# A table sigmoid for the decay queries, and another order for the small loads of the first slabs

## The chip, the cores and the metric

The kernel runs on the 8 cores of one Trainium2 chip, each with its own part of the tokens and all with the same weights. Each core has a tensor engine (PE), a vector engine (DVE), a scalar engine (ACT), GpSimd (POOL) and SyncE (SP), which run their own instruction streams and meet at semaphores. SP and POOL issue the DMA transfers, which share 16 DMA engines in each core. The metric is the device time of the slowest core in microseconds.

## The reference

The reference computes one decoder layer for 256 prompt tokens and 8 x 4 sampled tokens: a mixer with two groups of heads, a projection, and a gated feed-forward block. What the change touches is the head group with decayed state (HGRN2) and the norm ahead of it:

```python
u = rms_norm(x, norm_g) @ w_in
qa, fa, ia, ga, qb, kb, vb = jnp.split(u, SPLIT_POINTS, axis=-1)
z = fa.astype(jnp.float32)
log_f = jnp.logaddexp(log_lb, jnp.log1p(-lb) + jax.nn.log_sigmoid(z))
ka = (1.0 - lb) * jax.nn.sigmoid(-z)
qa = jax.nn.silu(qa.astype(jnp.float32))
```

`qa` are the decay queries (8 heads of 128, so 1024 columns), `lb` the lower bounds of the decay, made of an input. The rms_norm needs the sum of squares of each token of x. The other group is a sliding-window attention with a softmax and a bias by distance.

## The kernel before

All weights of the layer stream through each core as 192 slabs of 128 x 2048 f32, 1 MB each, in one written-out order. `raw` has five slots for them, and from slab 36 on up to three more (`raw_more`). A slab goes through four steps. SP loads it into a slot once the low half of the slab that had the slot is done (`load`, L400). ACT copies it to `wh` as a rounded high half (`high`, L554). DVE subtracts that from the slab and so makes the low half `wl` (`low`, L847). PE multiplies the stationary tokens with the high half, then with the low half (first pass and second pass). `wh` and `wl` have three slots each, freed by PE.

All other work is written between the slabs by hand: on each engine a function `at(i)` (on PE `before(i)`) holds what comes ahead of that engine's step for slab i. So an engine that waits inside `at(i)` holds back its step of slab i and all later slabs. Slabs 0 to 7 are the decay inputs f (two blocks of 512 columns, each for two tiles of tokens a and b, 24 products of PE a slab), 8 to 15 take keys and values in turn with attention queries, 32 to 39 are partly the decay queries, and so on; the feed-forward block begins at slab 60.

These pieces of the code come up in the prediction:

- Natural x (`n_a`, `n_b`, 1 MB for each tile, in two transfers) is loaded by SP (L421). ACT squares it with a sum in `at(7)` and `at(8)` (L593). DVE adds the sums, and PE's `square_sums` (L1279), one tiny product with the identity in `const`, moves the sums of the last 40 tokens of tile b to the rows where they are needed. DVE then takes the mean square (L870), ACT the root, DVE the reciprocals, and ACT the sigmoids of f (L576, L577) in `at(9)` and `at(10)`.
- The lower bounds are written by POOL to a scratch row in memory and read back to all 128 partitions (L475, two transfers of 512 KB, `one_lb` and `floor_lb`). DVE uses them in `at(11)` (L961).
- The line of biases by distance is one product of PE ahead of slab 5; ACT copies it in `at(6)` (L587). POOL writes it to memory and spreads it to rows, behind its wait for `square_sums`; SP reads the rows behind slabs 17 to 20.
- The decay queries come in two halves of 512 columns. For each, DVE adds two partial sums (L865). ACT then takes exp(-q) in `at(33)` and `at(39)` (L804), and DVE makes q / (1 + exp(-q)) of it in `at(34)` and `at(39)`:

```python
e = parts[0:OWN, 2 + j, :]
link(nc.vector.tensor_scalar(e, e, 1.0, E_MAX, ALU.add, ALU.min))
link(nc.vector.reciprocal(e, e))
```

followed by the product with q (L900). `link` makes the next instruction of the engine wait for this one.
- Around these steps, slabs 34 to 46 carry the ten level steps of the decay products: PE makes sums (L1318), ACT the exponential (L713), DVE the product (L1051), PE turns it (L1388), ACT copies it (L719), PE multiplies (L1400), DVE masks (L1064, L1073).

ACT evaluates its functions by tables of which one set is loaded at a time. The build puts an ACT_TABLE_LOAD in front of a function that the loaded set lacks; copies and squares never needed one here.

## Time and profile before

| | |
|---|---|
| time, 3 runs | median 710.82 us, 710.25 to 721.42 |
| the profiled execution's own time | 703.56 us |
| its span on the slowest core (core 5) | 701.5 us; the other cores 695.5 to 701.4 |
| PE, DVE, ACT, POOL busy | 82%, 81%, 66%, 3% of the span |
| DMA | 213.40 MB, mean 304 GB/s |
| granted clock of PE, mean | 0.956 |

The busy shares are means over stages with different limits: no engine is busy throughout, and the 16 DMA engines are not either in the first 300 us. What a change in one stage is worth is read from the waits in that stage. The profiled execution is 7.3 us shorter than the median of the timed runs. All rows shown are of core 5.

### The profile page before, as it was taken

What the parts mean: (1) busy time and instruction counts of PE and PEld (TensorE: products, weight loads), DVE (VectorE), ACT (ScalarE), POOL (GpSimd) and SP (SyncE); (2) the same over time, 40 slices, a digit from 0 to 9 for tenths busy, and PEclk for the clock granted to TensorE, in tenths of its full rate; (3) what the DMA queues carried; (4) which work ended last, traced back from release to release, by engine and by line L of the source; (5) the groups of instructions that cost most, each with busy time, mean ns of one, the idle gap of its engine ahead of it and who ended that gap; (6) DMA issues with size and microseconds to landing.
All of it is one profiled execution on the core that took longest, in us unless ns stands there. A gap on an engine that the chain in (4) does not pass through costs nothing.

```text
span 701.5 us, 6586 instructions; the slowest of 8 cores (695.5 to 701.5 us)
## 1 busy us (share of the span) xinstructions
PE 575.5 (82%) x2392; PEld 372.1 (53%) x2392; DVE 566.8 (81%) x442; ACT 461.4 (66%) x407; POOL 19.8 (3%) x37
## 2 busy tenths in 40 slices
PE   9898899999689799797898877767677669877675
PEld 7676566776457466454565444434344426444443
DVE  5733899686997968999999888888888856877777
ACT  3637776674566757777776566767767737666665
POOL 1301000000001000000000000000000000000000
PEclk9999999999899999999999989999999958999999
DMA  7999768978987696999999999999999996999995
GB/s 216 319 319 312 232 234 253 355 247 258 310 259 238 225 308 198 328 347 340 358 319 333 323 331 338 344 353 342 333 339 348 347 334 217 327 344 354 349 335 203
DMA packets 34504, 213.40 MB, mean 304 GB/s; under 512 B 5773, under 2 KB 6477, under 8 KB 9976
## 3 DMA queue, kind: packets, MB, share of 16 engines
q1 hardware_dynamic: 32744, 207.23, 87.9%
q0 software_dynamic: 1728, 5.76, 2.9%
q8 instruction: 19, 0.31, 0.2%
q14 instruction: 13, 0.11, 0.1%
HBM read 210.97 MB, written 2.90 MB: 305 GB/s over the span
## 4 chain that ended last, share of the span: by engine, by line
DMA 29%; DVE 24%; PE 21%; ACT 10%; issue 6%; DVEq 0%; ACTq 0%
DMA raw<-in_weights 29%; DVE wl L847 17%; ACT wh L554 7%; PE bank L1230 4%; PE bank L1245 4%; PE bank L1242 3%; PE bank L1234 2%; PE bank L1253 1%; PE bank L1256 1%; PE bank L1449 1%; PE bank L1298 1%; DVE parts L899 1%; DVE reg_s L1126 1%; PE bank L1272 1%; PE bank L1422 1%
## 5 line engine op out<-in xcount | busy, mean ns | idle before, releaser
L847 DVE TENSOR_TENSOR wl<-raw,wh 128x2048 fp32r<-128x2048 f32 x150 | 341.2, 2281 | 94.6 <-ACT wh L554 89.6
L554 ACT ACTIVATE wh<-raw 128x2048 fp32r<-128x2048 f32 (+1 forms) x149 | 282.0, 1901 | 103.7 <-DMA raw<-in_weights 77.7
L1245 PE MATMUL bank<-wl,own_s 128*104 128x512 f32 x448 | 135.9, 427 | 67.7 <-DVE wl L847 66.7
L1245 PEld LDWEIGHTS bank<-wl,own_s 128*104 128x104 f32 x448 | 72.7, 178 | 127.3 <-DVE wl L847 107.5
L1242 PE MATMUL bank<-wh,own_s 128*104 128x512 f32 x448 | 134.0, 423 | 4.1 <-ACT wh L554 4.0
L847 DVE TENSOR_TENSOR wl<-raw_more,wh 128x2048 fp32r<-128x2048 f32 x43 | 97.7, 2285 | 12.5 <-ACT wh L554 12.2
L554 ACT ACTIVATE wh<-raw_more 128x2048 fp32r<-128x2048 f32 x43 | 81.9, 1911 | 31.6 <-DMA raw_more<-in_weights 22.5
L1242 PEld LDWEIGHTS bank<-wh,own_s 128*104 128x104 f32 x448 | 76.6, 178 | 37.8 <-ACT wh L554 8.5
L1230 PE MATMUL bank<-wh,reg_x 128*128 128x512 f32 (+1 forms) x320 | 78.3, 397 | 3.0 <-ACT wh L554 3.0
L1256 PE MATMUL bank<-wl,reg_x 128*104 128x512 f32 x176 | 52.5, 421 | 24.0 <-DVE wl L847 23.4
L1230 PEld LDWEIGHTS bank<-wh,reg_x 128*128 128x128 f32 (+1 forms) x320 | 58.2, 184 | 20.2 <-issue 3.4
L1253 PE MATMUL bank<-wh,reg_x 128*104 128x512 f32 x176 | 51.2, 414 | 6.0 <-DVE ga L865 5.7
L1256 PEld LDWEIGHTS bank<-wl,reg_x 128*104 128x104 f32 x176 | 28.2, 175 | 46.4 <-DVE wl L847 38.6
L1234 PE MATMUL bank<-wl,reg_x 128*128 128x512 f32 (+1 forms) x160 | 39.8, 391 | 1.2 <-DVE wl L847 1.2
L1253 PEld LDWEIGHTS bank<-wh,reg_x 128*104 128x104 f32 x176 | 29.9, 176 | 19.7 <-DVE ga L865 6.1
L1234 PEld LDWEIGHTS bank<-wl,reg_x 128*128 128x128 f32 (+1 forms) x160 | 28.8, 180 | 9.1 <-DVE wl L847 1.7
L1272 PE MATMUL bank<-wl,reg_x 128*104 128x512 f32 x64 | 18.3, 407 | 8.3 <-DVE wl L847 8.3
L567 ACT ACTIVATE parts<-bank 40x512 f32<-40x512 f32 x28 | 16.5, 590 | 10.7 <-PE bank L1245 10.4
L1267 PE MATMUL bank<-wh,reg_x 128*104 128x512 f32 x64 | 17.8, 399 | 1.0 <-ACT wh L554 0.7
L1272 PEld LDWEIGHTS bank<-wl,reg_x 128*104 128x104 f32 x64 | 9.9, 168 | 15.7 <-DVE wl L847 13.1
L713 ACT ACTIVATE qb<-bank 104x512 f32<-104x512 f32 x10 | 6.0, 602 | 17.2 <-PE bank L1318 17.2
L1485 PE MATMUL bank<-sums 128*64 128x512 f32 x53 | 13.5, 393 | 0.0
(280 smaller groups left out, 411.7 us busy)
## 6 DMA issues: line engine op xcount, KB each, us to landing
raw<-in_weights SPq DMA_DIRECT2D x148, 1024.0 KB, 13.7
raw_more<-in_weights SPq DMA_DIRECT2D x43, 1024.0 KB, 13.7
reg_h<-in_x_a SPq DMA_DIRECT2D x4, 256.0 KB, 8.9
raw<-in_weights SPq DMA_DIRECT2D x4, 256.0 KB, 8.4
reg_h<-in_x_b SPq DMA_DIRECT2D x4, 256.0 KB, 9.4
reg_s<-in_state_in POOLq DMA_DIRECT2D x2, 512.0 KB, 9.8
sample_state<-reg_s POOLq DMA_DIRECT2D x2, 512.0 KB, 10.5
qa<-in_n_a SPq DMA_DIRECT2D x1, 512.0 KB, 20.9
```

The lines of the kernel that those rows point to most:

```text
L554: nc.scalar.activation(wh[:, i % WH, cols], raw_of(i)[:, cols], ACT.Copy).then_inc(high_done, 1)
L567: nc.scalar.activation(parts[0:OWN, n % 2, :], bank[b][LOW:STAT, :], ACT.Copy).then_inc(s["lo_done"], 1)
L847: tt(wl[:, i % WL, cols], raw_of(i)[:, cols], wh[:, i % WH, cols].bitcast(F32), ALU.subtract).then_inc(low_done, 1)
L1230: mm(out[t], x[t][:, 4 * q + k, rows[t]], hi[:, k, :], start=(q == 0 and k == 0 and x is xh), stop=False)
L1234: ins = mm(out[t], xh[t][:, 4 * q + k, rows[t]], lo[:, k, :], start=False, stop=(q == 3 and k == 3))
L1242: mm(bank[b][0:STAT, :], own_s[:, slot[4 * q + k], :], hi[:, k, :], start=(q == 0 and k == 0), stop=False)
L1245: ins = mm(bank[b][0:STAT, :], own_s[:, slot[4 * q + k], :], lo[:, k, :], start=False, stop=(q == 3 and k == 3))
L1253: mm(bank[n][0:STAT, :], stat, hi[:, n, :], start=first, stop=False)
L1256: ins = mm(bank[n][0:STAT, :], stat, lo[:, n, :], start=False, stop=False)
L1267: mm(bank[n][0:STAT, :], stat[:, 4 * half + k, :], hi[:, k, :], start=False, stop=False)
L1272: ins = mm(bank[n][0:STAT, :], stat[:, 4 * half + k, :], lo[:, k, :], start=False, stop=(half == 1 and k == 3))
L1485: mm(bank[b][0:LOW, :], sums01[:, 0:LOW], sums01[:, 0:BLK], start=True, stop=True)
```

## The change

Three things, on three queues.

First, the decay queries' sigmoid is taken by ACT's table in place of exp: ACT computes sigmoid(q) directly (L802 of the new kernel), and DVE loses the tensor_scalar and the reciprocal.

Second, SP loads natural x of both tiles behind slab 7 (before: tile a behind slab 5, tile b behind slab 6) and `const` behind slab 8 (before: slab 7). On PE `square_sums` moves from the front of slab 7 to the front of slab 8, and on ACT the copy of the bias line from slab 6 to slab 8.

Third, POOL issues the loads of the lower bounds' rows once seven low halves are done, behind its fills of own_s and of the biases (before: ahead of these, once x is split).

```diff
@@ SP
-                t = i - 5
-                if t in (0, 1):
+                for t in range(2 if i == 7 else 0):
                     for half in range(2):
                         sp.dma_start(x_nat[t][half], (n_a, n_b)[t][:, 1024 * half:1024 * half + 1024])\
                             .then_inc(s[f"nat_in{t}"], 16)
-                if i == 7:
+                if i == 8:
                     sp.dma_start(const[:, :], c_all).then_inc(s["const_in"], 16)
@@ POOL
             pool.wait_ge(s["xl_done"], 8)
-            pool.wait_ge(s["lb_out"], 16)
-            for n, to in enumerate((one_lb, floor_lb)):
-                pool.dma_start(to, bass.AP(lb_rows.tensor, 1024 * n, [[0, P], [1, 1024]])).then_inc(s["lb_in"], 16)
             pool.wait_ge(s["dry_done"], 1)
...
             nc.gpsimd.memset(s_bias, NEG).then_inc(s["bias_set"], 1)
 
+            pool.wait_ge(low_done, 7)
+            pool.wait_ge(s["lb_out"], 16)
+            for n, to in enumerate((one_lb, floor_lb)):
+                pool.dma_start(to, bass.AP(lb_rows.tensor, 1024 * n, [[0, P], [1, 1024]])).then_inc(s["lb_in"], 16)
             pool.wait_ge(s["ssq_done"], 1)
@@ ACT
-                if i == 6:
+                if i == 8:
                     act.wait_ge(s["line_done"], 1)
...
             def silu(n, j, to):
 
-                if n == 0:
-                    act.wait_ge(s["sum_done"], 3 + j)
-                    nc.scalar.activation(parts[0:OWN, 2 + j, :], to[0:OWN, BLK * j:BLK * j + BLK], ACT.Exp, scale=nrs[0:OWN, 0:1])\
-                        .then_inc(s["sig_done"], 1)
-                    return
                 act.wait_ge(s["sum_done"], 3 + n + j)
                 nc.scalar.activation(parts[0:OWN, 2 + j, :], to[0:OWN, BLK * j:BLK * j + BLK], ACT.Sigmoid, scale=rs[0:OWN, 0:1])\
                     .then_inc(s["sig_done"], 1)
@@ DVE
                 dve.wait_ge(s["sig_done"], n + j + 1)
-                if n == 0:
-                    e = parts[0:OWN, 2 + j, :]
-                    link(nc.vector.tensor_scalar(e, e, 1.0, E_MAX, ALU.add, ALU.min))
-                    link(nc.vector.reciprocal(e, e))
@@ PE
-                if i == 7:
+                if i == 8:
                     square_sums()
```

SP's queue of transfers from slab 3 on, before; `qa`, `qb`, `ga` and `reg_s` are where natural x goes:

```order
L400 DMA raw<-in_weights 128x2048 x3
L421 DMA qa<-in_n_a 128x1024
L421 DMA qb<-in_n_a 128x1024
L400 DMA raw<-in_weights 128x2048
L421 DMA ga<-in_n_b 128x1024
L421 DMA reg_s<-in_n_b 128x1024
L400 DMA raw<-in_weights 128x2048
L424 DMA const<-in_c_all 128x843
```

The same queue after, where lines have moved up by one or two (its first row begins at slab 3 too):

```order
L399 DMA raw<-in_weights 128x2048 x5
L419 DMA qa<-in_n_a 128x1024
L419 DMA qb<-in_n_a 128x1024
L419 DMA ga<-in_n_b 128x1024
L419 DMA reg_s<-in_n_b 128x1024
L399 DMA raw<-in_weights 128x2048
L422 DMA const<-in_c_all 128x843
```

Slabs 6 and 7 now stand ahead of the four transfers of natural x, and slab 8 ahead of the constants.

ACT at the two halves of the decay queries (L804), before. First the half in `at(33)`, with the softmax of `at(34)` behind it, then the one in `at(39)`, between the copies of the turned softmax and level 4:

```order
L554 ACTIVATE wh<-raw 128x2048
L804 ACTIVATE parts<-qa,nrs 40x512
L554 ACTIVATE wh<-raw 128x2048
L671 ACTIVATE ast<-ast 128x5
...
L682 ACTIVATE ga<-bank 40x128
L804 ACTIVATE parts<-qa,nrs 40x512
L713 ACTIVATE qb<-bank 104x512
L719 ACTIVATE lv_t<-bank 128x416
L554 ACTIVATE wh<-raw_more 128x2048
```

The same two places on ACT after:

```order
L553 ACTIVATE wh<-raw 128x2048
L802 ACT_TABLE_LOAD
L802 ACTIVATE parts<-qa,rs 40x512
L553 ACTIVATE wh<-raw 128x2048
L670 ACT_TABLE_LOAD
L670 ACTIVATE ast<-ast 128x5
...
L681 ACTIVATE ga<-bank 40x128
L802 ACT_TABLE_LOAD
L802 ACTIVATE parts<-qa,rs 40x512
L712 ACT_TABLE_LOAD
L712 ACTIVATE qb<-bank 104x512
L718 ACTIVATE lv_t<-bank 128x416
```

Four table loads are new, one ahead of each sigmoid and one ahead of the next exponential.

## Rows read from the trace of the kernel before

**Rows 1.** Page, part 4: chain that ended last, shares by engine.

```profile
DMA 29%; DVE 24%; PE 21%; ACT 10%; issue 6%; DVEq 0%; ACTq 0%
```

**Rows 2.** Chain of waits in order of time: start, length, engine and line.

```profile
390.87 22.04 DMA raw<-in_weights
```

**Rows 3.** Windows: busy of PE, PEld, DVE, ACT, POOL; clock, DMA share, GB/s.

```profile
265.00:270.00 5.00, 5.00 (x28) 3.22 (x27) 5.00 (x3) 3.21 (x4) 0.00 (x0) 1.00 0.00 2
300.00:400.00 100.00, 84.84 (x348) 54.09 (x347) 95.64 (x84) 73.34 (x55) 2.68 (x3) 0.95 1.00 338
```

**Rows 4.** Timeline, ACT, slabs 6, 7: start, length, operation, [idle before, releaser].

```profile
47.49 1.92 ACT L554 ACTIVATE wh<-raw 128x2048 fp32r<-128x2048 f32 x1 [3.54 <-DMA raw<-in_weights]
53.77 1.92 ACT L554 ACTIVATE wh<-raw 128x2048 fp32r<-128x2048 f32 x1 [2.29 <-DMA raw<-in_weights]
```

**Rows 5.** Timeline, PE, both passes of slab 6 and the start of slab 7.

```profile
49.46 3.92 PE L1230 MATMUL bank<-wh,reg_x 128*128 128x512 f32 x16 [0.25 <-ACT wh L554]
53.22 1.98 PE L1234 MATMUL bank<-wl,reg_x 128*128 128x512 f32 x8
58.20 0.29 PE L1279 MATMUL bank<-ssum,const 128*40 128x1 f32 x2 [3.01 <-DVE ssum L946]
58.42 5.28 PE L1230 MATMUL bank<-wh,reg_x 128*128 128x512 f32 x16
```

**Rows 6.** Timeline, one issue; then DMA issues: KB, us from issue to landing.

```profile
16.53 0.62 SPq L421 DMA_DIRECT2D qb<-in_n_a  x1
...
qb<-in_n_a SPq DMA_DIRECT2D x1, 512.0 KB, 26.5
reg_h<-lb_rows POOLq DMA_DIRECT2D x1, 512.0 KB, 15.7
```

**Rows 7.** Timeline, the chain behind square_sums: mean square, slab 9's copy, first f.

```profile
63.40 0.14 DVE L870 TENSOR_SCALAR rs<-bank 40x1 f32<-40x1 f32 x1
67.98 1.93 ACT L554 ACTIVATE wh<-raw 128x2048 fp32r<-128x2048 f32 x1
76.33 1.22 DVE L961 TENSOR_TENSOR reg_h<-reg_h,reg_l 128x1024 f32<-128x1024 f32 x1
```

**Rows 8.** Timeline at slab 34, first half of the queries; last row a window.

```profile
172.75 0.21 ACT L671 ACTIVATE ast<-ast 128x5 f32<-128x5 f32 x1 [7.02 <-DVE ast L918]
174.83 0.41 DVE L898 TENSOR_SCALAR parts<-parts 40x512 f32<-40x512 f32 x1
175.04 1.90 ACT L554 ACTIVATE wh<-raw 128x2048 fp32r<-128x2048 f32 x1
175.28 3.35 DVE L899 RECIPROCAL parts<-parts 40x512 f32<-40x512 f32 x1
180.87 2.29 DVE L847 TENSOR_TENSOR wl<-raw,wh 128x2048 fp32r<-128x2048 f32 x1
183.21 2.04 PE L1245 MATMUL bank<-wl,own_s 128*104 128x512 f32 x4 [4.82 <-DVE wl L847]
...
175.00:185.00 10.00, 5.18 (x19) 3.63 (x18) 9.76 (x11) 4.92 (x6) 0.41 (x1) 0.79 0.84 294
```

**Rows 9.** Timeline at slab 39, second half of the queries.

```profile
197.65 0.73 ACT L804 ACTIVATE parts<-qa,nrs 40x512 f32<-40x512 f32 x1
199.27 3.34 DVE L899 RECIPROCAL parts<-parts 40x512 f32<-40x512 f32 x1
204.75 2.29 DVE L847 TENSOR_TENSOR wl<-raw_more,wh 128x2048 fp32r<-128x2048 f32 x1
204.86 0.73 PE L1400 MATMUL bank<-lv_t 128*40 128x40 f32 x8 [2.29 <-DVE kv_b L1073]
207.35 1.45 PE L1245 MATMUL bank<-wl,own_s 128*104 128x512 f32 x4
```

**Rows 10.** Timeline, ACT: a table load and the ACTIVATE behind it.

```profile
228.00 1.28 ACT L808 ACT_TABLE_LOAD   x1
229.30 0.72 ACT L808 ACTIVATE parts<-ga,rs 40x512 f32<-40x512 f32 x1
```

More of the change, by code:

```diff
@@ L54 @@
 NEG = -1e30
-E_MAX = 1e38
 LB_FLOOR = 1e-20
@@ L361, in layer_kernel @@
             ss2_done ms2_done rt2_done rstd2 gsig gs_done inner_done inner_t inh_done inl_done y_done y_sent
-            dry_set dry_done pool_outs seq_dve seq_act seq_pool""".split()
+            dry_set dry_done pool_outs seq_dve seq_act""".split()
         s = {n: ctx.enter_context(nc.semaphore(n)) for n in names}
```

## The prediction

> **What bounds the kernel now.** I read first the chain of work that ended last: no resource holds it throughout [rows 1]. In order of time it runs through DVE, ACT and PE, and from 390.87 us on in long stretches through the transfers of weight slabs [rows 2]. The windows then say whether time won early reaches the end. From 265 to 270 us the DMA engines stand still (share 0.00, 2 GB/s), because every raw slot is full and SP waits for a low half; from 300 to 400 us their share is 1.00 at 338 GB/s [rows 3]. So the last 430 us are a stream of fixed length that starts when the engines release slots at about 268 us. What the engines win before that point starts this stream earlier and should come out in full at the end; a gain behind it would be lost. All three edits lie before it. The reader is to ask of each edit one thing: does it shorten the engines' path to 268 us?
>
> **The loads behind slabs 7 and 8, and what moves with them.** Before, natural x for tile a stands ahead of slab 6, and for tile b ahead of slab 7. ACT therefore gets slab 6 at 47.49 us and slab 7 at 53.77 us, both after waits for DMA [rows 4]. The squares of tile b come behind that, and PE has to have their sum in front of slab 7: it ends slab 6 at 53.22 + 1.98 = 55.20 us and stands 3.01 us until the tiny square_sums product at 58.20 us. It then takes 5.28 us for the 16 products of slab 7's first pass [rows 5], where slab 6 took 3.92.
>
> After, slabs 6 and 7 precede 2 MB of natural x, and square_sums stands ahead of slab 8. When do they land? SP's queue brings the same 4 MB in another order, so each piece has at the latest the time of the piece whose place it takes: slab 6 that of tile a, of which the last part landed at 16.53 + 26.5 = 43.0 us [rows 6]; slab 7 that of slab 6, 47.5 us; tile a that of tile b, halfway to the next row, some 50.6 us; tile b that of slab 7, 53.8 us [rows 4]. The constants follow at 3.1 us for each MB (2 MB from 47.49 to 53.77 us), behind slab 8: 58.3 us. The lower bounds' rows, 1 MB that was under way among the first of these, has left, so the true times should be up to 3 us earlier. ACT now has to square tile a (some 2 us) before it copies slab 7 (1.9 us): the high half is ready by 54.6 us, and PE wants it at 55.2. Tile b's squares end by 57 us, the constants land by 58.3, and PE wants both at 60. So PE runs slabs 6 and 7 without a stop: 55.20 us and one more slab at slab 6's 5.74 us (53.22 - 49.46 + 1.98 [rows 5]) make 60.9 us by ends, or 60.3 by starts, since successive passes overlap by 0.2 to 0.3 us. The cover is thin on paper, 0.6 us, and some 3 us more if the rows' leaving helps.
>
> That saves less than PE's wait, because another wait is next: DVE's mean square of the band needs square_sums, and ACT's square root, the reciprocals and the sigmoids follow it. DVE had this step at 63.40 us, since the low half of slab 8 stood in front of it [rows 7]. After, it comes 0.4 us behind square_sums, at 60.7 to 61.3 us, so the chain behind it starts **2.4 us** earlier (2.1 to 2.7). Slab 8 on PE, with as many products as slab 6 and so some 5.7 us, covers most of this chain and of the copy of slab 9 behind it (63.40 to 67.98 us and 1.93 us [rows 7]); both move alike. What follows (f, its logarithms, up to the decay sums) is one chain on DVE and ACT and moves as a whole. Lower bound: 0, if the chain from 76 us waits for something else. Upper: 3.0 us of wait and 5.28 - 3.92 us of slow products, 4.4. I take 2.4, which is nearest to the row that comes next.
>
> The lower bounds' rows are issued by POOL once slab 6's low half is done: with slab 6 in at 43 us that is 47 us at the latest. They took 15.7 us to land [rows 6]; that is 63 us, and DVE wants them at 76.33 - 2.4 = 74 us [rows 7]. Cost nothing, with 11 us of cover. POOL's other steps: the fill of own_s comes earlier; the mask pad, the bias line, its rows and the gains of heads stand behind square_sums and come 2 to 3 us later, at 61 us; SP asks for the rows of biases only behind slab 17's load, whose slot slab 12's low half frees, and that stands on DVE behind the f of 76.33 us [rows 7] and more: over 15 us for two transfers of under 0.4 MB, where one of 0.5 MB took 15.7 beside the slabs. The copy of the bias line moves from ACT's slab 6 to 8, where it no longer holds two high halves behind PE's slab 4; only slab 8 needs it. Nothing.
>
> **The sigmoid, first half of the queries.** DVE loses two instructions for each half: a tensor_scalar (0.41 us) and a reciprocal of 40x512, which takes 3.35 us, and 3.34 us for the other half [rows 8, 9]. At slab 34 both lie on the path: the low half of slab 34 waits for them until 180.87 us, and PE, with its high pass done, stands 4.82 us until 183.21 us; over these 10 us its granted clock is 0.79, part of the time at the lower of its two levels, and its four products take 2.04 us [rows 8]. Without them the low half could start at 180.87 - 0.45 - 3.38 = 177.0 us; the high half that it needs is done at 175.04 + 1.90 = 176.94 us. So 3.8 us go there. The chain of DVE stays closed to slab 38 (its masks, products and low halves follow one another), and about **3.65 us** arrive there.
>
> What is added: four table loads on ACT, two round each sigmoid, at 1.28 us each [rows 10]. The first pair costs nothing. The load for the sigmoid has no wait in front of it and runs while ACT waits for the block sum and then for PE; the one for the exponentials runs in the 7.02 us that ACT waits for the shifts of the softmax [rows 8].
>
> **The second half** is different: there ACT has no such wait. Before, its exponential starts at 197.65 us with no idle time in front of it [rows 9]. Moved up by 3.65 us, ACT comes to the place at 194.0 us, loads (195.3), takes the sigmoid (196.0), loads again (197.3), takes level 4's exponential (197.9) and copies (198.3), and slab 39's high half ends at 200.2 us. The low half then runs to 202.6 us, where it ran to 207.04 before. That is 4.45 us, so that of 3.8 us of work removed only 0.8 come out; 2.56 us of loads and an ACT that becomes the bound take the rest. PE gains a little more: its idle stretch ahead of 204.86 us, 2.29 us, is gone, and with it the slow products of slab 39. Its low pass ends at 203.7 us in place of 207.35 + 1.45 = 208.80 us [rows 9]. Behind it the chain of waits stays with PE for the next slabs. So the sigmoid brings **5.1 us**. Bounds: 3.6 (nothing from the second half, no clock) to 3.65 + 3.8 + 2 for the clock (half of 2.04 at slab 34, as much at 39) = 9.4, if ACT turned out to be ahead there.
>
> The Trainium skill ("ScalarE: Activation LUTs", What ACT_TABLE_LOAD costs) gives 1283 ns for the load and some 1380 ns more for a drain at every switch; in its Rules for kernel authors it advises to do all work of one table set before changing it, which speaks against this edit. Here the ACTIVATE behind a load starts 0.02 us after it [rows 10], so this trace shows the first number and not the second. By the skill's figures, as an estimate, the four loads would be 10.6 us in place of 5.1.
>
> **The sum**, against the profiled execution's own 703.56 us: 703.56 - 2.4 - 5.1 = 696.1 us. The three timed runs have a median of 710.82 us, 7.3 us above the profiled one; I carry the difference over: 710.82 - 7.5 = **703.3 us**.
>
> **Rivals.**
> 1. The second half pays in full: ACT is early enough to hide both loads, and PE keeps its clock. 2.4 + 9.4 = 11.8 us, 699.0 us. For it: the granted clock of 0.79 [rows 8]. Against it: ACT has no idle time ahead of the second exponential [rows 9]. 0.15.
> 2. Only the sigmoid counts: the early chain waits for something else (natural x, or the bounds' rows), and its 2.4 us are nil. 705.7 us. 0.13.
> 3. A table switch holds ACT for twice its row. Then slab 39's high half ends 2.56 us later, the low half at 205.2 us, PE's pass at 206.2, and the sigmoid brings 2.6 us: 705.8 us. Against it: the 0.02 us of [rows 10]. 0.07. The drain of the Trainium skill's page, above, would be such a hold.
> 4. The stream is the bound earlier than I read, and swallows most: about 709.5 us. Against it: the standstill at 265 us. 0.10.
> 5. Slower: natural x, now behind slab 7, blocks ACT. ACT is in order, so slab 7's high half, slab 8's and the root queue behind tile a. If tile a lands at T, slab 7 starts on PE at T + 4 and DVE's mean square comes at T + 4 + 5.74 + 0.4; that is later than 63.40 us from T = 53.3 us, and it eats the sigmoid's 5.1 us too from T = 58.4. At 61 us, 10 us past my bound, the kernel takes 713 us. Against it: the order of the queue, which puts 50.6 us as the bound. 0.06.
>
> **Numbers.** The forecast keeps 0.49, with its own range of 701 to 705.5 us. The 8 in 10 reach from rival 1, with the two upper bounds met in part, to rival 4: 697 to 709.5 us. Two per cent, about what a measurement of this kernel can tell from no change, are 14.2 us: faster than 696.6 us would want both upper bounds at once, 0.07; slower by as much wants rival 5 and more, 0.02; within 2%, 0.91.
>
> **What would show it.** Right: square_sums near 61 us with no idle PE before it, slab 8 near 61; PE's wait for slab 34's low half about 1 us and no low clock behind it; the second sigmoid framed by two loads with ACT busy throughout; the standstill of the DMA ending near 260 us in place of 268. Wrong: ACT waiting for natural x past 51 us; a wait for the bounds' rows at f; a gap beside a table load; the standstill gone or later while the early stages are shorter.

## The result, and the profile after

The kernel went from 710.54 us (median of 4 runs, 709.41 to 721.42) to 703.87 us (median of 4 runs, 700.98 to 723.87). The ratio is 0.9893 [0.9861, 0.9925]: 1.07% of 710.54 us, or 7.6 us [5.3, 9.9], where 7.5 were forecast. The ratios leave out disturbed runs, such as the longest ones of these two ranges.

The profiled execution of the changed kernel does not show this at its end: its own time is 702.9 us (span 700.6), only 0.7 us below that of before. That difference is not one of like with like: the 703.56 us of before lie below each of its four timed runs, the 702.9 us are one of the timed runs of the changed kernel. So I compare places in the trace instead. The place is the end of DVE's low half of a slab, as a median of the eight cores. At slab 42 it was 224.36 us before and is 217.39 us after, at slab 90 it was 381.95 and is 374.53: 7.0 and 7.4 us earlier. In this one execution the lead then falls to 2.7 us at the last slab. In a second profile of the same kernel, on another chip, it does not (9.2 us at slab 90, 9.0 at the end, against the same trace of before). The end of a single execution scatters by several microseconds; the places up to slab 90 agree to within 2 us between these two profiles.

All rows below are of core 6, the slowest here; those of before are of core 5. PE at slabs 6, 7 and 8, beside [rows 5]:

```profile
49.51 3.79 PE L1220 MATMUL bank<-wh,reg_x 128*128 128x512 f32 x16
53.14 1.98 PE L1224 MATMUL bank<-wl,reg_x 128*128 128x512 f32 x8
54.95 3.79 PE L1220 MATMUL bank<-wh,reg_x 128*128 128x512 f32 x16
58.58 1.98 PE L1224 MATMUL bank<-wl,reg_x 128*128 128x512 f32 x8
60.48 0.24 PE L1269 MATMUL bank<-ssum,const 128*40 128x1 f32 x2
60.65 1.66 PE L1220 MATMUL bank<-wh,reg_x 128*128 128x512 f32 x6
```

No bracket stands on these lines: PE waits for nothing, and the 3.01 us ahead of `square_sums` are gone, and with them the slow 5.28 us behind it. ACT, at the natural x and slabs 7 and 8, beside [rows 4]:

```profile
47.43 1.06 ACT L592 ACTIVATE qa<-qa 128x1024 f32<-128x1024 f32 x1 [5.99 <-DMA qb<-in_n_a]
49.53 1.90 ACT L553 ACTIVATE wh<-raw 128x2048 fp32r<-128x2048 f32 x1
56.62 1.92 ACT L553 ACTIVATE wh<-raw 128x2048 fp32r<-128x2048 f32 x1 [2.53 <-DMA raw<-in_weights]
```

SP's issues of the last piece of natural x and of the constants, and what they took to land, beside [rows 6]:

```profile
30.44 0.51 SPq L419 DMA_DIRECT2D reg_s<-in_n_b  x1
...
35.04 0.74 SPq L422 DMA_DIRECT2D const<-in_c_all  x1
```

```profile
reg_s<-in_n_b SPq DMA_DIRECT2D x1, 512.0 KB, 21.4
...
const<-in_c_all SPq DMA_DIRECT2D x1, 421.5 KB, 24.1
```

Tile a lands by 47.43 us (bound of the prediction: 50.6), tile b at 30.44 + 21.4 = 51.8 (53.8), the constants at 59.1 us, behind their bound of 58.3 and 1.3 us ahead of PE. DVE, beside [rows 7]:

```profile
60.84 0.14 DVE L864 TENSOR_SCALAR rs<-bank 40x1 f32<-40x1 f32 x1
...
73.78 1.22 DVE L951 TENSOR_TENSOR reg_h<-reg_h,reg_l 128x1024 f32<-128x1024 f32 x1
```

From the slowest core of before to the slowest core here, the mean square comes 2.56 us earlier (the forecast was 60.7 to 61.3 us), and so does the first f (2.55). Core by core the mean square moves by 0.6 us (core 6) to 4.0 us (core 7), and the median from 62.58 to 60.72 us. Now slab 34, the first half of the queries, beside [rows 8], first the timeline of ACT, DVE and PE, then the window:

```profile
158.47 1.28 ACT L802 ACT_TABLE_LOAD   x1
159.77 0.73 ACT L802 ACTIVATE parts<-qa,rs 40x512 f32<-40x512 f32 x1
...
163.17 1.28 ACT L670 ACT_TABLE_LOAD   x1
170.21 0.21 ACT L670 ACTIVATE ast<-ast 128x5 f32<-128x5 f32 x1 [5.76 <-DVE ast L908]
...
172.29 0.74 DVE L890 SCALAR_TENSOR_TENSOR qa<-qa,rs,parts 40x512 f32<-40x512 f32 x1
...
174.53 2.29 DVE L841 TENSOR_TENSOR wl<-raw,wh 128x2048 fp32r<-128x2048 f32 x1
...
177.15 1.09 PE L1235 MATMUL bank<-wl,own_s 128*104 128x512 f32 x4
```

```profile
175.00:185.00 10.00, 7.59 (x34) 4.91 (x33) 9.89 (x11) 7.55 (x8) 0.41 (x1) 1.00 0.89 275
260.00:265.00 5.00, 5.00 (x28) 3.20 (x27) 4.94 (x3) 3.21 (x4) 0.00 (x0) 1.00 0.16 28
265.00:270.00 5.00, 4.66 (x20) 2.94 (x19) 4.97 (x5) 1.76 (x2) 0.00 (x0) 1.00 1.00 362
```

The low half starts 6.34 us earlier, PE no longer waits for it, its four products take 1.09 us in place of 2.04, and the clock of the same window is 1.00 in place of 0.79. The second table load ends at 164.45 us, 5.76 us before ACT is wanted. The last two rows show that the standstill of the transfers has moved up by about one window [rows 3]: in steps of 1 us they restart at 270 us before and at 264 us here. The prediction had 268 and 260 us, so the move is 6 us and not 8.

The second half, at slab 39, on ACT, DVE and PE, beside [rows 9]:

```profile
191.58 1.28 ACT L802 ACT_TABLE_LOAD   x1
192.88 0.72 ACT L802 ACTIVATE parts<-qa,rs 40x512 f32<-40x512 f32 x1
193.62 1.28 ACT L712 ACT_TABLE_LOAD   x1
193.63 0.74 DVE L890 SCALAR_TENSOR_TENSOR qa<-qa,rs,parts 40x512 f32<-40x512 f32 x1 [1.01 <-ACT parts L802]
194.91 0.60 ACT L712 ACTIVATE qb<-bank 104x512 f32<-104x512 f32 x1
...
195.54 0.69 DVE L1041 TENSOR_TENSOR reg_h<-qa,qb 104x512 f32<-104x512 f32 x1 [1.16 <-ACT qb L712]
...
195.80 1.91 ACT L553 ACTIVATE wh<-raw_more 128x2048 fp32r<-128x2048 f32 x1
...
197.85 2.29 DVE L841 TENSOR_TENSOR wl<-raw_more,wh 128x2048 fp32r<-128x2048 f32 x1 [0.90 <-ACT wh L553]
...
200.19 1.17 PE L1235 MATMUL bank<-wl,own_s 128*104 128x512 f32 x4 [1.25 <-DVE wl L841]
```

ACT runs from 191.58 to 197.71 us without a stop, and DVE waits for it three times (1.01, 1.16, 0.90 us). So ACT is the bound here, as the prediction had it. PE's part came out on three cores only: there slab 39's four products of the low pass take 1.17 us, on the five others 1.91 to 2.04, against 1.45 to 1.92 before. Last, the chain that ended last, its shares and three of its long pieces, beside [rows 1, 2]:

```profile
DMA 33%; DVE 21%; PE 20%; ACT 10%; issue 7%; DVEq 0%; ACTq 0%
```

```profile
352.18 18.92 DMA raw<-in_weights
...
375.46 23.39 DMA raw<-in_weights
...
403.22 18.10 DMA raw<-in_weights
```

### The profile page after: what moved, and what is told of

Same layout as the page of the kernel before. It is cut to its first block, busy times and chain, and to the rows that moved or that the text cites. A ratio compares the mean times of both kernels' runs of the same rounds, so it can differ in the third digit from the quotient of the medians.

```text
span 700.6 us, 6587 instructions; the slowest of 8 cores (693.1 to 700.6 us)
## 1 busy us (share of the span) xinstructions
PE 575.0 (82%) x2392; PEld 371.4 (53%) x2392; DVE 559.0 (80%) x438; ACT 467.0 (67%) x411; POOL 17.9 (3%) x37
## 3 DMA queue, kind: packets, MB, share of 16 engines
q0 software_dynamic: 1728, 5.76, 3.1%
## 4 chain that ended last, share of the span: by engine, by line
DMA 33%; DVE 21%; PE 20%; ACT 10%; issue 7%; DVEq 0%; ACTq 0%
DMA raw<-in_weights 33%; DVE wl L841 16%; ACT wh L553 7%; PE bank L1220 4%; PE bank L1235 3%; PE bank L1224 2%; PE bank L1232 2%; PE bank L1246 1%; PE bank L1243 1%; PE bank L1439 1%; PE bank L1288 1%; PE bank L1262 1%; PE bank L1412 1%; PE bank L1257 0%; PE bank L1475 0%
## 5 line engine op out<-in xcount | busy, mean ns | idle before, releaser
L1235 PE MATMUL bank<-wl,own_s 128*104 128x512 f32 x448 | 134.3, 423 | 71.2 <-DVE wl L841 70.2
L1232 PE MATMUL bank<-wh,own_s 128*104 128x512 f32 x448 | 132.3, 419 | 4.9 <-ACT wh L553 4.9
L1232 PEld LDWEIGHTS bank<-wh,own_s 128*104 128x104 f32 x448 | 74.9, 175 | 39.0 <-ACT wh L553 8.3
L1246 PE MATMUL bank<-wl,reg_x 128*104 128x512 f32 x176 | 54.6, 435 | 21.5 <-DVE wl L841 20.9
L1243 PE MATMUL bank<-wh,reg_x 128*104 128x512 f32 x176 | 53.1, 426 | 7.7 <-DVE ga L859 5.7
L1243 PEld LDWEIGHTS bank<-wh,reg_x 128*104 128x104 f32 x176 | 30.5, 180 | 22.4 <-DVE ga L859 6.1
L1262 PE MATMUL bank<-wl,reg_x 128*104 128x512 f32 x64 | 18.3, 407 | 9.8 <-DVE wl L841 9.8
L1257 PE MATMUL bank<-wh,reg_x 128*104 128x512 f32 x64 | 17.7, 399 | 0.3 <-DVE reg_x L1100 0.3
L1257 PEld LDWEIGHTS bank<-wh,reg_x 128*104 128x104 f32 x64 | 10.3, 168 | 5.0 <-DVE reg_x L1100 0.8
```

What stands on the lines that cost most here:

```text
L1232: mm(bank[b][0:STAT, :], own_s[:, slot[4 * q + k], :], hi[:, k, :], start=(q == 0 and k == 0), stop=False)
L1235: ins = mm(bank[b][0:STAT, :], own_s[:, slot[4 * q + k], :], lo[:, k, :], start=False, stop=(q == 3 and k == 3))
L1243: mm(bank[n][0:STAT, :], stat, hi[:, n, :], start=first, stop=False)
L1246: ins = mm(bank[n][0:STAT, :], stat, lo[:, n, :], start=False, stop=False)
L1257: mm(bank[n][0:STAT, :], stat[:, 4 * half + k, :], hi[:, k, :], start=False, stop=False)
L1262: ins = mm(bank[n][0:STAT, :], stat[:, 4 * half + k, :], lo[:, k, :], start=False, stop=(half == 1 and k == 3))
```

## The experiments

They ran on four other chips: e1_loads to e4_tanh on one, a_again, d44, d64 and e8_root on the second, d120, e7_bounds and e9_both on the third, e10_order on the fourth. The kernel before was timed beside them on each, with medians of 703.2 to 704.2 us, so ratios are compared, not times. The table gives places in the profiled execution of each kernel: the start of the first f, and the end of DVE's low half of four slabs, in us, medians of the eight cores. The kernel before was profiled once, ahead of the prediction, so places of different lines can be of different chips; how long a step takes within one execution is the safer reading. The diffs are extracts.

| kernel | first f | slab 34 | slab 42 | slab 90 | last slab | ratio to before |
|---|---|---|---|---|---|---|
| before | 75.53 | 182.35 | 224.36 | 381.95 | 694.94 | 1 |
| changed | 73.66 | 176.86 | 217.39 | 374.53 | 692.21 | 0.9893 [0.9861, 0.9925] |
| a_again | 73.29 | 176.29 | 215.92 | 372.70 | 685.96 | 0.9881 [0.9845, 0.9917] |
| e1_loads | 72.89 | 179.89 | 221.55 | 378.55 | 691.35 | 0.9983 [0.9966, 0.9999] |
| e2_sigmoid | 74.18 | 177.38 | 217.58 | 374.18 | 686.27 | 0.9918 [0.9885, 0.9951] |
| e3_half | 73.41 | 176.42 | 218.39 | 375.01 | 688.38 | 0.9926 [0.9908, 0.9945] |
| e4_tanh | 73.19 | 176.71 | 213.64 | 371.09 | 682.78 | 0.9875 [0.9856, 0.9894] |
| d44 | 73.12 | 176.30 | 216.88 | 379.65 | 692.65 | 0.9975 [0.9955, 0.9996] |
| d64 | 73.42 | 176.46 | 216.23 | 380.84 | 692.33 | 0.9984 [0.9962, 1.0007] |
| d120 | 73.23 | 176.35 | 215.84 | 372.19 | 685.59 | 0.9902 [0.9880, 0.9925] |
| e7_bounds | 74.24 | 177.27 | 216.85 | 373.92 | 686.84 | 0.9906 [0.9880, 0.9932] |
| e10_order | 72.25 | 176.42 | 215.97 | 372.53 | 687.22 | 0.9873 [0.9845, 0.9902] |
| e8_root | 70.99 | 174.30 | 214.90 | 371.71 | 684.59 | 0.9896 [0.9849, 0.9944] |
| e9_both | 71.19 | 175.54 | 213.54 | 370.95 | 685.95 | 0.9873 [0.9843, 0.9902] |

**The parts alone.** e1_loads is the changed kernel with the old exponential and reciprocal put back; e2_sigmoid is the kernel before with ACT's branch of the exponential and the two DVE instructions taken out:

```diff
                 dve.wait_ge(s["sig_done"], n + j + 1)
-                if n == 0:
-                    e = parts[0:OWN, 2 + j, :]
-                    link(nc.vector.tensor_scalar(e, e, 1.0, E_MAX, ALU.add, ALU.min))
-                    link(nc.vector.reciprocal(e, e))
```

> The new order of the loads alone, with the exponential and the reciprocal of the kernel before. Landmarks are the ends of DVE's low halves, as medians of the eight cores. My theory (the early chain gains what the mean square gains, the sigmoid the rest, and all of it comes out at the end): the low half of slab 32 ends 1.9 us earlier than before, that of slab 42 still 1.9 us, and the time falls by 2 us, to a ratio of 0.997. The rival (the stream of the weights takes the early gain back): the same 1.9 us at slabs 32 and 42, and a ratio of 1.000. A third reading, that the whole gain comes from the loads: 7 us at slab 42, ratio 0.989.

> The table sigmoid alone, with the loads in their old order. My theory: slab 32 ends as before (within 0.3 us), slab 34 3.7 us earlier, slab 38 3.8, slab 39 4.4, slab 42 5.1 us earlier, and the time falls by 5 us or a little more, ratio 0.992. The rival of the stream: the same at slab 42, ratio 0.998 or above. The rival of the table switch that holds ACT twice as long: slab 38 as above, slab 42 only 2.6 us earlier.

Measured: ratios of 0.9983 and 0.9918. The savings, 0.17% and 0.82%, add to 0.99%; the changed kernel has 1.07% and, in a_again, 1.19%. So the sigmoid carries most of it, and within these intervals nothing is lost between the two. The loads are worth 1.2 us by time, half of the term forecast, with an interval that goes from nothing to 2.4.

> The changed kernel once more, beside the three others of this call and on their chip, so that they can be compared without a change of chip. My theory: ratio 0.990, and the landmarks of its first trace within 1 us of the start's scatter: slab 32 between 160.5 and 161.5 us, slab 50 between 249.5 and 251 us. The reading that its gain was a matter of the first chip: ratio 0.995 or above.

The changed kernel by itself again, as the standard for the places: 695.42 us, 0.9881, so the gain is no matter of the first chip. Slab 32 ends at 160.84 us as expected, slab 50 at 248.83, ahead of the 249.5 to 251 expected.

**The second half.** e3_half gives only the second half its exponential and reciprocal back (`n == 0 and j == 1` in both places). e4_tanh takes the table loads away: the sigmoid of q is (1 + tanh(q/2))/2, at the price of one more tensor_scalar of DVE in each half.

```diff
+                if n == 0:
+                    act.wait_ge(s["sum_done"], 3 + j)
+                    nc.scalar.activation(parts[0:OWN, 2 + j, :], to[0:OWN, BLK * j:BLK * j + BLK], ACT.Tanh, scale=hrs[0:OWN, 0:1])\
+                        .then_inc(s["sig_done"], 1)
+                    return
@@ DVE
+                if n == 0:
+                    e = parts[0:OWN, 2 + j, :]
+                    link(nc.vector.tensor_scalar(e, e, 1.0, None, ALU.add))
```

(`hrs` is half of `rs`, and takes its place in the product with q.)

> The changed kernel with the sigmoid for the first half of the queries only; the second half (slab 39) keeps the exponential, the tensor_scalar and the reciprocal, and so one pair of table loads is gone. My theory, that the two loads round the second sigmoid take back most of what its reciprocal cost: slab 38 ends 5.7 us earlier than before, as in the changed kernel, slab 39 also 5.7 (changed kernel 6.3), slab 42 5.7 to 5.9 (changed kernel 7.0); the time is 1.2 us above the changed kernel's, ratio 0.991. If the second half had paid in full, slab 42 would be only 3.2 us earlier than before and the time 3.8 us above the changed kernel's, ratio 0.995.

> The changed kernel with the same sigmoid written as (1 + tanh(q/2))/2: tanh stands in the table set that the exponentials use, so all four new table loads go, for one tensor_scalar of 40x512 (0.41 us on DVE) in each half. My theory, that the loads at slab 39 are on the path and PE is next behind them: slab 38 ends 0.45 us later than in the changed kernel (5.3 us earlier than before), slab 39 2.2 us earlier than in the changed kernel (8.5 before), slab 42 1.8 us earlier (8.8), the time 1.8 us below the changed kernel's, ratio 0.987. If the loads are hidden, as a rival has it, slabs 38 to 42 are all 0.5 to 0.9 us later than in the changed kernel and the ratio is 0.990 or above.

e3_half: 0.9926; slab 42 is 1.0 us later than in the first profile of the changed kernel and 2.5 later than in a_again. So by the places the second half is worth one to two and a half microseconds, not the 3.8 of the removed work. By time it is 2.3 to 3.2 us (0.9893 and 0.9881 against 0.9926), between the 1.2 and the 3.8 us of the two theories, and the intervals overlap. The step within an execution tells more. From slab 38's low half to slab 39's it takes 8.13 us with the reciprocal (before, e1_loads, e3_half), 7.51 with the table sigmoid (changed, a_again) and 4.75 in e4_tanh: of the 3.8 us taken from DVE 0.6 come out there. e4_tanh: 694.65 us, 0.9875; the low half of slab 39 ends 2.65 us earlier than in a_again, that of slab 42 2.28 us. ACT at slab 39 of e4_tanh, core 1:

```profile
191.94 0.73 ACT L804 ACTIVATE parts<-qa,hrs 40x512 f32<-40x512 f32 x1
192.55 0.60 ACT L713 ACTIVATE qb<-bank 104x512 f32<-104x512 f32 x1
```

The two ACTIVATEs stand next to each other, and the 2 x 1.28 us of loads come out at slab 39, almost one to one. This confirms the working of the second half: removing them pays what the loads had taken. The Trainium skill ("ScalarE: Activation LUTs", Table sets: the hidden batching unit) puts tanh in the set of exp; the trace agrees, since no load stands between them. By time alone e4_tanh can't be told from a_again (0.9875 and 0.9881).

**Where a gain comes out.** Three kernels put 7 us of useless DVE work (four linked reciprocals of 40x256 on a tile of its own) ahead of one low half, 44, 64 or 120 (on core 0 from 223, 295 and 465 us on):

```diff
+                if i == 64:
+                    for _ in range(4):
+                        link(nc.vector.reciprocal(spare[:, :], spare[:, :]))
```

> The changed kernel with about 6.8 us of idle work on DVE (four reciprocals of 40x256 on a scratch tile, in a chain) ahead of its low half of slab 44, that is before the stream of weights has started for good. My theory, that time before the stream comes out in full at the end: slab 50 ends 6 to 6.8 us later than in the changed kernel, the lag stays to the end, and the time is 6 us longer than the changed kernel's in the same call, ratio to before 0.999. The rival, that the stream is the bound by itself and swallows what the engines win or lose: the same lag at slab 50, under 2 us at the end, ratio 0.992.

> The same 6.8 us of work on DVE ahead of its low half of slab 64, that is behind the start of the stream. My theory: at slab 70 the engines lag by 6 us, the slots in reserve take this up, the lag is gone by slab 110 or so, and the time is that of the changed kernel, at most 1.5 us longer, ratio 0.990 to 0.992. The rival, that the engines bound the kernel throughout: the lag stays, the time is 6 us longer, ratio 0.999.

> The changed kernel with the same four linked reciprocals of 40x256 (7 us of DVE) ahead of the low half of slab 120, at about 460 us, where ACT waits for slabs and the DMA share is 1.00. Theory (from about 400 us on the transfers set the pace and several are outstanding at any time, so a stop of DVE is made up): the low half of slab 120 ends 5 to 7 us later than in the changed kernel, that of slab 140 at most 2 us, the end at most 1.5 us; ratio to the kernel before 0.987 to 0.991. Rival (no reserve anywhere: slots come free that much later, the stream shifts as it did behind slabs 44 and 64): 6 us or more stay to the end, ratio 0.996 to 0.999.

d44 is 6.96 us behind a_again at slab 44 and 6.7 at the end. d64 is 7.1 us behind at slab 64, 8.1 from slab 70 to 90, and 6.4 at the end: this contradicts my reading that a stream of fixed length runs from 268 us on, by which it should have been absorbed. The 6.4 are a median of two unlike halves (3.8 us on cores 0 to 3; 7.0 on cores 4 to 7, whose mean granted clock is 0.92 in this execution); by the ratios the loss is 7 us (0.9984 against 0.9881). d120 is 6.26 us behind at slab 120, 0.88 at slab 130 and 0.26 ahead at slab 140: absorbed, and 0.9902 by time. The windows of d64 (core 7), of a_again at the same time (core 2) and of d120 (core 0):

```profile
300.00:305.00 5.00, 0.00 (x0) 0.00 (x0) 4.93 (x4) 0.00 (x0) 0.00 (x0) 0.72 0.50 165
305.00:310.00 5.00, 4.98 (x14) 3.53 (x15) 4.97 (x6) 2.01 (x2) 0.00 (x0) 0.60 0.63 221
```

```profile
300.00:305.00 5.00, 4.44 (x17) 2.77 (x18) 4.97 (x6) 2.49 (x4) 0.00 (x0) 1.00 0.99 326
305.00:310.00 5.00, 3.25 (x12) 1.54 (x11) 2.74 (x3) 4.97 (x5) 0.00 (x0) 1.00 1.00 359
```

```profile
465.00:470.00 5.00, 2.37 (x12) 1.25 (x10) 4.90 (x4) 3.35 (x5) 0.00 (x0) 1.00 0.99 341
470.00:475.00 5.00, 0.97 (x2) 0.71 (x3) 4.96 (x3) 1.47 (x1) 0.00 (x0) 0.69 1.02 342
```

The reader is to look at the last two numbers of a row, DMA share and GB/s. At 295 us the same stop makes the transfers run dry, 0.50 and 0.63 where a_again has 0.99 and 1.00: slots come free later, and there is not enough outstanding to bridge it. That alone is 4.4 us of transfer time lost on this core, and all eight cores show the dip. At 465 us the share stays at 0.99 and above through the stop (0.94 and above on every core), and the loss is made up. So the transfers become the bound somewhere between these two stops. The chain of waits has its first long DMA piece at 390.87 us in before [rows 2], at 352.18 in the changed kernel; no stop was tried there. A share of 1.00 at 300 us said only that they were busy.

**The loads taken apart.** e7_bounds puts the lower bounds' rows back to their old place, once x is split. e10_order does the reverse: the rows stay late, and natural x, the constants, `square_sums` and the copy of the bias line go back to where they were.

```diff
@@ e7_bounds, POOL
             pool.wait_ge(s["xl_done"], 8)
+            pool.wait_ge(s["lb_out"], 16)
+            for n, to in enumerate((one_lb, floor_lb)):
+                pool.dma_start(to, bass.AP(lb_rows.tensor, 1024 * n, [[0, P], [1, 1024]])).then_inc(s["lb_in"], 16)
@@ e10_order, SP
-                for t in range(2 if i == 7 else 0):
+                t = i - 5
+                if t in (0, 1):
```

> The changed kernel with one part undone: POOL loads the lower bounds' rows at their old place, once x is split, ahead of its fills. So 1 MB runs beside slabs 3 to 6 again, and the rows land before 50 us in place of 59.3. Theory (with natural x behind slab 7 PE sets square_sums, not the landings; the rows are covered either way): the mean square stays at 60.3 us (59.9 to 60.9) by the median of the cores, the first f at 73.3, and the time is the changed kernel's, ratio to the kernel before 0.985 to 0.991. Rival (the rows' leaving is what made the order fit): natural x and slab 7 land up to 3 us later, the mean square comes at 61.5 to 63 us, the first f 1 to 2.5 us later, and the ratio is 0.990 to 0.994.

> The other half of what e7_bounds undid: the lower bounds' rows stay at their new late place, and natural x, the constants, square_sums and the copy of the bias line go back to the old ones (natural x ahead of slabs 6 and 7). With the rows at their old place the new order of natural x brought nothing (first f at 74.24 us in e7_bounds, 74.18 with both old). Theory A (the rows' leaving is the whole gain, since it brings every landing behind slab 5 some 3 us forward, in either order): PE waits less than 1 us ahead of square_sums, the mean square stands at 60.2 to 60.8 us by the median of the cores, the first f at 73.2 to 73.7; ratio to the kernel before as the changed kernel, 0.987 to 0.991. Theory B (each half is worth something only with the other, because in the old order PE still has to have tile b's squares ahead of slab 7): PE stands 1 to 3 us ahead of square_sums, the mean square at 61.0 us or later, the first f at 74.0 or later; ratio 0.989 to 0.993.

e7_bounds: the mean square moves from 60.34 us to 61.31 by the median of the cores, and the first f from 73.29 to 74.24. That is neither theory's number, nearer to the rival's 1 to 2.5 us; d120, on the same chip and the same up to slab 120, has 73.23. It is also where both old places had it (e2_sigmoid, 74.18): by the medians, with the rows early, the new order of natural x brings nothing. It does narrow the spread: the mean square of the slowest core is at 62.15 us in e7_bounds, 64.67 in e2_sigmoid and 64.98 in before. e10_order: mean square at 59.31 us, first f at 72.25, a microsecond earlier than the changed kernel. With the rows late, the old order is no worse. In e7_bounds (core 2), ACT still waits for tile a past 50 us:

```profile
50.99 1.06 ACT L591 ACTIVATE qa<-qa 128x1024 f32<-128x1024 f32 x1 [7.18 <-DMA qb<-in_n_a]
```

In e10_order (core 7), `square_sums` stands ahead of slab 7 and PE does not wait for it, on any core; the mean square follows slab 8's low half at 56.65 us (cores 3 and 7; 58.7 to 60.9 on the others):

```profile
54.72 0.24 PE L1270 MATMUL bank<-ssum,const 128*40 128x1 f32 x2
...
56.65 0.14 DVE L865 TENSOR_SCALAR rs<-bank 40x1 f32<-40x1 f32 x1
```

So theory A holds, and more than it asked (it had the mean square at 60.2 us or later): the rows' leaving, 1 MB that no longer runs beside slabs 3 to 6, is the whole gain of the early loads, by the medians of single executions; the ratios of e7_bounds, e10_order and the changed kernel are too close to tell. Its extra microsecond is gone by slab 16 (98.94 us against 98.82): cores 0 and 7, early at slab 9, are 3.4 and 3.6 us behind a_again at slab 28.

**More from the same places.** e8_root issues the constants ahead of natural x behind slab 7, puts `square_sums` back ahead of slab 7, and the mean square, the root and the reciprocals ahead of slab 8. e9_both is e8_root and e4_tanh together.

```diff
@@ SP
+                if i == 7:
+                    sp.dma_start(const[:, :], c_all).then_inc(s["const_in"], 16)
@@ ACT
-                if i == 9:
+                if i == 8:
                     act.wait_ge(s["ms_done"], 1)
@@ PE
-                if i == 8:
+                if i == 7:
                     square_sums()
```

> The changed kernel with the root of the norm taken a slab earlier: the constants come ahead of natural x (both behind slab 7), square_sums is back in front of slab 7, and the mean square, the square root and the reciprocals stand on DVE and ACT ahead of slab 8 in place of slab 9. My theory, that after the change the early path runs through square_sums, the root and the sigmoids (median start of the mean square 60.7 us): the mean square comes at 55 us, slab 9's low half ends at 65.4 (67.3 in the changed kernel), the first f at 69.7 us (73.7), slab 32 ends 3.9 us earlier than in the changed kernel, and the time is 3.9 us shorter, ratio 0.984. If the early path is set by the landings or by PE, slab 32 comes under 1.5 us earlier. If natural x lands too late for square_sums at slab 7, PE stands there and slab 32 is later than in the changed kernel.

> The two best edits together: half the decay query times (1 + tanh of half of it) in place of the table sigmoid, so that none of the four table loads is left, and the constants ahead of natural x, the square sums ahead of slab 7 and the mean square and the root ahead of slab 8. Theory (the engines bind up to about 380 us, so that what is won ahead of that comes out): the loads' gain of e4_tanh (2.3 us at slab 42) and the root's of e8_root (1.0 us at slab 42) are won at different places and add; low half 42 ends at 212.2 to 213.2 us where the changed kernel has 215.9 and e4_tanh 213.6, and the ratio to the kernel before is 0.984 to 0.988. Rival (the level steps between slabs 33 and 42 are one chain with a limit of its own, which took back more than half of the root's lead): no step beyond e4_tanh, 213.6 us at slab 42 and 0.987 to 0.989.

e8_root: 0.9896, where 0.984 was expected: no gain by time. The mean square comes at 55.3 us as expected, the first f only 2.3 us earlier (70.99, expected 69.7), and the lead at slab 42 is 1.0 us. Core by core it is lost in different places: cores 0, 4 and 6 lose theirs between slabs 9 and 32, cores 1 and 2 a good part between slabs 32 and 37, and at slab 42 cores 3 and 7 still have 3.2 us and core 5 has 1.9. On core 4, ACT, idle time ahead of a copy, and a window behind it:

```profile
86.45 1.91 ACT L553 ACTIVATE wh<-raw 128x2048 fp32r<-128x2048 f32 x1 [6.12 <-DMA raw<-in_weights]
```

```profile
90.00:95.00 5.00, 4.19 (x10) 2.87 (x11) 5.00 (x4) 5.00 (x5) 0.00 (x0) 0.50 0.42 147
```

There the next slab was late, PE stood, and then worked at a granted clock of 0.50. What takes the lead on the other cores stays open. e9_both: 0.9873; slab 42 ends at 213.54 us where e4_tanh has 213.64. Its rival was right: no step beyond e4_tanh, and by time none of e4_tanh, e9_both, e10_order and the changed kernel can be told apart.

## Why the prediction came out, step by step

**The sigmoid's first half: right.** 3.8 us were to go at slab 34. From slab 32's low half to slab 34's it takes 19.24 us in before and 19.25 in e1_loads, and 15.45 to 15.49 in all ten executions with the table sigmoid at slab 34, by the medians of the cores: 3.8 us. The first pair of loads cost nothing, as worked out, with 5.76 us to spare at the softmax.

**The second half: right about ACT, in its times too; on PE only in part.** Less the 2.4 us of the early loads, the prediction had ACT at the place at 191.6 us, level 4's exponential at 194.9, slab 39's high half done at 197.8 and PE's low pass at 201.3. The trace has 191.58, 194.91, 197.71 and 201.36. To a tenth this is luck: the prediction was worked out on core 5, the trace is of core 6, and on five cores the slow products of slab 39, which were to be gone, are there, and PE's pass ends between 201.55 and 202.68 us (in a_again on one core). The length of the step is not luck (7.50 to 7.52 us from slab 38 to 39 in every execution with the table sigmoid there but e8_root, which has 7.12). What decided this was [rows 9] without idle time ahead of the exponential: an engine that has no slack there pays for loads in full. e4_tanh gets the 2.56 us back. By the median of the cores the sigmoid is worth 7.0 - 1.9 = 5.1 us at slab 42, the forecast's number; over all executions with it in both halves, the way from slab 32 to 42 is 4.9 to 6.3 us shorter than in before, and e2_sigmoid has 5.8 us by time.

**The price of a table switch: right.** All four loads take 1.28 us, and the ACTIVATE behind three of them starts 0.01 to 0.02 us later (the fourth waits for DVE), so rival 3 is out. The Trainium skill's drain of some 1380 ns at a switch ("ScalarE: Activation LUTs", What ACT_TABLE_LOAD costs) is not seen in these rows.

**The early loads: the term was probably too large, and its cause was the wrong one.** 2.4 us came from the slowest core, where the mean square stood at 63.40 us. By the median of the cores it stood at 62.58 and is now at 60.72: 1.9 us. On the chip that ran both parts alone it is 1.3 (61.24 in e2_sigmoid, 59.95 in e1_loads), and against a_again 0.9. Only two traces have the old places, and their cores run from 59.98 to 64.98 us, so the size stays loose; by time it is 1.2 us, from nothing to 2.4. With the old order each core waits for its own landings, and the slowest core is not a measure of the others. And the step credited the new order of natural x, through PE's wait of 3.01 us, while it put the lower bounds' rows down as free with "some 3 us more if the rows' leaving helps". The runs show the reverse, by the medians of single executions: e7_bounds, with the new order but early rows, gains nothing; e10_order, with late rows alone, gains it all. That the rows cost nothing was right. The bound on tile a (50.6 us, "up to 3 us earlier" without the rows) was well put: 50.99 us with them in e7_bounds (49.86 by the median of the cores), 47.43 without (46.31). I had the number for this and used it as a reserve, not as the term.

**The stream of fixed length from 268 us: wrong.** "a gain behind it would be lost" fell to d64: a stop of 7 us behind that point, which comes out with 6.4 us at the end. At 295 us the engines still set the pace; d120 shows where a loss is swallowed. Only losses were tried; that a gain of that size behind 268 us would come out is not shown. The sum did not suffer, since all three edits lie ahead of both points, and d44 comes out in full as both readings have it. The step that failed is the reading of a DMA share of 1.00 [rows 3] as the bound, over the chain, which had named 390.87 us [rows 2]. The Trainium skill ("Perfetto Trace Analysis", Identifying the Most-Contended Engine) warns that occupancy of the 16 DMA engines misleads; these runs agree: at 300 us the share of a_again is 1.00, and the stop that is made up at 465 us is not made up there.

**The sum** of 7.5 us met 7.6, and that close it is luck: the interval is 5.3 to 9.9, the early term was probably 0.5 to 1.5 us too large, and the sigmoid's 5.1 are the low end of what the other executions show. Carrying it to the median was right; made against the profiled execution alone it gave 696.1 us, which took 702.9. **The rivals:** 2 is out by the first f, 1.3 us earlier in e1_loads than in e2_sigmoid, and by time only just (0.9983, up to 0.9999); 1 by the second half and by the interval, which leaves out 11.8 us; 4 by d44; 5 by the landings.

## What to carry to other kernels

Ask of a busy transfer engine what a stop of the computing engines would do to it: it is the bound only if it stays busy through that stop, and here the chain of waits stood on the right side of both stops where the share did not. A table switch is free where ACT waits anyway and costs its 1.28 us where it doesn't; a function of the set already loaded, even with one more cheap DVE instruction, avoids the question (2.65 us at slab 39 here, not to be told apart by time). When several loads are moved at once, the one that leaves the crowd may be the whole gain; and a term read from the slowest core belongs to that core.

## What the hardware showed

A stop of 7 us, behind which PE runs out of work (0.00 to 0.90 us busy from 300 to 305 us in d64), leaves PE slow: in d64 the granted clock is 0.72 and 0.60 in the windows of 300 to 310 us (core 7; 0.50 to 0.87 on all cores), in d120 0.69 in that of 470 to 475 us, in e8_root 0.50 on core 4 behind a wait. In d64 the lag grows from 7.1 us at slab 64 to 8.1 at slab 70, so a stop may cost more than its own length where the engines are the bound.

The same kernel can end with a lead of 2.7 us in one profiled execution and of 9.0 in another, with the same lead at slab 90 to within 2 us. From slab 90 to the end the first one takes 317.7 us, before 313.0, the twelve others 311.5 to 315.0; 3.4 of its 4.7 us more than before fall between slabs 90 and 120. The chip is a candidate: on the first one both kernels were timed some 7 to 8 us longer than on the others (710.54 and 703.87 us against 703.8 and 695.42), while the trace of before, at 703.56 us, looks like the others. Which chip that trace is of is not known, so why the lead was lost stays open.
